# Row vectors spread by TensorE, an earlier third tile, turned tiles in two bank pairs, and the last pair's sums on VectorE, in a two-layer hybrid kernel

**Profiler page.** One profiled execution on the slowest core, in us unless ns is written; L12 is line 12 of the kernel. 1 busy time (PEld: TensorE's weight loads), 2 busy tenths in 40 slices (PEclk: granted clock), 3 DMA queues, 4 the chain that ended last, 5 costly groups with the idle time before them and its releaser, 6 DMA issues.

```text
span 1133.3 us, 15725 instructions; the slowest of 8 cores (1120.3 to 1133.3 us)
## 1 busy us (share of the span) xinstructions
PE 1086.8 (96%) x6252; PEld 956.3 (84%) x6252; DVE 763.1 (67%) x950; ACT 476.2 (42%) x702; POOL 313.8 (28%) x340
## 2 busy tenths in 40 slices
PE   5899899999999999999889999989998999999998
PEld 5898788888888888887668888889888999999996
DVE  3697989988988898877566778883444301424367
ACT  3873544444444443534344337461215212124355
POOL 2359335555455346110100003110004000301120
PEclk7999999999999999999989999999999999999999
DMA  9630364545555645447868876853328526988892
GB/s 262 220 131 19 103 157 101 165 108 137 143 131 135 145 129 163 107 127 233 244 154 247 260 220 185 255 186 98 109 80 286 198 75 188 334 278 267 295 303 83
DMA packets 71330, 200.02 MB, mean 177 GB/s; under 512 B 8344, under 2 KB 9752, under 8 KB 71256
## 3 DMA queue, kind: packets, MB, share of 16 engines
q1 hardware_dynamic: 51448, 140.50, 39.8%
q0 software_dynamic: 19808, 58.50, 19.6%
HBM read 162.01 MB, written 42.73 MB: 181 GB/s over the span
## 4 chain that ended last, share of the span: by engine, by line
PE 83%; DVE 7%; DMA 6%; ACT 2%; issue 1%; SPq 1%; POOL 0%; DVEq 0%; POOLq 0%; ACTq 0%
PE ps L960 21%; PE ps L962 21%; PE ps L961 21%; PE ps L1224 15%; DMA w_corner<-in_weights 3%; DMA x_edge<-in_x 1%; DVE ring_lo L1785 1%; PE ps L1019 1%; DMA h_f<-h_scratch 1%; PE ps L1266 1%; PE ps L996 1%; DVE y_st L1794 1%; DVE y_st L1799 1%; DVE a_lo L1811 1%; DVE w_lo L1756 1%
## 5 line engine op out<-in xcount | busy, mean ns | idle before, releaser
L960 PE MATMUL ps<-a_hi,w_hi 128*128 128x512 f32 (+1 forms) x416 | 149.7, 360 | 0.3 <-DVE w_lo L1756 0.3
L962 PE MATMUL ps<-a_hi,w_lo 128*128 128x512 f32 (+1 forms) x416 | 148.3, 356 | 0.0
L961 PE MATMUL ps<-a_lo,w_hi 128*128 128x512 f32 (+1 forms) x416 | 148.3, 356 | 0.0
L960 PE MATMUL ps<-ring_hi 128*128 128x512 f32 x308 | 121.9, 396 | 10.1 <-DVE ring_lo L1783 9.9
L961 PE MATMUL ps<-ring_lo,ring_hi 128*128 128x512 f32 x308 | 120.9, 393 | 0.0
L962 PE MATMUL ps<-ring_hi,ring_lo 128*128 128x512 f32 x308 | 120.9, 392 | 0.0
L1881 DVE SCALAR_TENSOR_TENSOR conv<-u_t,cols,conv 128x1023 f32<-128x1023 f32 x80 | 104.5, 1306 | 18.7 <-ACT conv L1503 17.2
L960 PE MATMUL ps<-t_hi,sum_hi 128*128 128x512 f32 x240 | 93.4, 389 | 0.0
L961 PE MATMUL ps<-t_lo,sum_hi 128*128 128x512 f32 x240 | 93.4, 389 | 0.0
L962 PE MATMUL ps<-t_hi,sum_lo 128*128 128x512 f32 x240 | 93.4, 389 | 0.0
L960 PEld LDWEIGHTS ps<-a_hi,w_hi 128*128 128x128 f32 x416 | 78.7, 189 | 12.0 <-issue 0.4
(11 more groups left out here) (296 smaller groups left out, 2586.4 us busy)
## 6 DMA issues: line engine op xcount, KB each, us to landing
w_raw<-in_weights SPq DMA_DIRECT2D x94, 512.0 KB, 4.8
raw_more<-in_weights SPq DMA_DIRECT2D x48, 512.0 KB, 7.9
sum_scratch<-conv POOLq DMA_DIRECT2D x66, 256.0 KB, 4.4
w_own<-in_weights SPq DMA_DIRECT2D x32, 512.0 KB, 7.0
w_raw<-sum_scratch SPq DMA_DIRECT2D x44, 256.0 KB, 4.1
w_raw<-in_weights SPq DMA_DIRECT2D x44, 256.0 KB, 4.8
w_raw<-g_scratch SPq DMA_DIRECT2D x33, 256.0 KB, 4.0
g_scratch<-conv POOLq DMA_DIRECT2D x11, 512.0 KB, 5.5
```

What stands on the lines that cost most here:

```text
L960: mm(dst, lhs[0], rhs[0], start=start, stop=False, skip_group_check=more)
L961: mm(dst, lhs[0], rhs[1], start=False, stop=False, skip_group_check=more)
L962: return mm(dst, lhs[1], rhs[0], start=False, stop=stop, skip_group_check=more)
```

**Old kernel.**

| what | value |
|---|---|
| time, median of three runs | 1130.98 us (1130.9 to 1134.45) |
| the profiled execution | 1135.14 us, span of its slowest core 1133.3 us |
| spans of the eight cores | 1120.3 to 1133.3 us |
| busy, of the span | TensorE 1086.8 us (96%), VectorE 763.1, ScalarE 476.2, GpSimd 313.8 |
| TensorE busy in 10 to 20 us | 0.07 of 10 us |
| granted clock of TensorE, 10:15, 15:20, 20:25, 25:30, 30:35, 35:40 us | 0.80, 0.50, 0.50, 0.84, 0.85, 0.81 |
| busy in 50 to 70 us: TensorE, VectorE, ScalarE, GpSimd | 20.0, 18.7, 17.7, 11.2 us |
| scaling of the edge table on VectorE (L1849), one low part on GpSimd (L746) | 4958 ns, 1274 ns |
| one project, mix and turn of a tile in the full-clock stretch | about 6.0 us of TensorE |

**Reference program.**

```python
def reference(x, ...):
    for layer in range(2):
        h = rms_norm(x, gains[0])
        m = pool_mixer(h, ...) if layer == 0 else retention(h, ...)
        x = x + rms_norm(m, gains[1])
        h = rms_norm(x, gains[2])
        f = conv_glu(h, ...)          # w_up, causal conv of width 3, silu(gate) * val, w_down
        x = x + rms_norm(f, gains[3])

def pool_mixer(h, w_groups, scale):
    # group g: trailing mean over POOL_WINDOWS[g] positions minus the token
    ...
    y = jnp.einsum('bsgc,gcd->bsgd', diff, w_groups).reshape(b, s, d)
    return y * scale
```

**Patch.** Three row vectors are loaded as one row each at the head of SyncE's queue, and TensorE spreads them over the partitions by a product with a row of ones; two are kept by ScalarE, one is read by VectorE from PSUM. The three broadcast loads on GpSimd's queue, and the wait between them, are gone. The root and table of the third tile stand ahead of the edge copy and of `pool_low(1)`. The last four turned tiles alternate between two pairs of PSUM banks, and VectorE's queue at the end of pooling is written out in another order. At the first block product of the up-projection some VectorE work changes places. The sums of the last pair of gated tokens are formed by VectorE (`sum_last_tokens`) and stored, without accumulating stores.

```diff
@@ -480,10 +481,14 @@
 
+        def first_turn_bank(t):
+            return 6 if t in (TH + 1, TH + 3) else 4
+
         def turn_bank(t):
             return (0, 2, 0, 2, 4, 6, 4, 6)[t]
 
         edge_psum = ps[:, 6:8, 0:KT // 2 * EDGE]
+        SCALE_BANK = 6
...
@@ -493,6 +498,7 @@
         EVEN_STORES, ODD_STORES = 5 * 16, 3 * 16
+        ALL_EVEN, ALL_ODD = EVEN_STORES * (KD - 1) + 2 * 16, ODD_STORES * (KD - 1) + 2 * 16
         PRODUCTS = 6
...
@@ -658,6 +664,12 @@
 
+            def first_row(ap):
+                return ap.rearrange("(o n) -> o n", o=1)
+
+            sp.dma_start(pool_scale_b[0:1, :], first_row(pool_scale)).then_inc(rows_in, 16)
+            sp.dma_start(gain_post[0:1, :], first_row(norm_gain[0, 1])).then_inc(rows_in, 16)
+            sp.dma_start(gain_pre[0:1, :], first_row(norm_gain[0, 2])).then_inc(rows_in, 16)
             maps = pool_w.rearrange("g (c p) n -> p (g c) n", p=P)
...
@@ -671,8 +683,8 @@
                     sp.dma_start(x_edge[:, :], last_rows).then_inc(edge_in, 16)
-                    sp.dma_start(edge_m[:, :], edge_tables).then_inc(edge_table_in, 16)
-                    sp.dma_start(small[:, :], small_tables).then_inc(small_in, 16)
+                    sp.dma_start(edge_m[:, :], edge_tables).then_inc(edge_in, 16)
+                    sp.dma_start(small[:, :], small_tables).then_inc(edge_in, 16)
             first_half, second_half = slice(0, HALF), slice(HALF, d)
...
@@ -686,11 +698,11 @@
                 elif product == 6:
-                    sp.wait_ge(sums_stored, 32 * k + 16)
+                    sp.wait_ge(sums_stored, 32 * k + (16 if k < KD - 1 else 32))
                 elif product == 7:
-                    sp.wait_ge(g_stored[0], EVEN_STORES * (k + 1))
+                    sp.wait_ge(g_stored[0], EVEN_STORES * (k + 1) if k < KD - 1 else ALL_EVEN)
                 elif product in (5, 4, 2):
-                    sp.wait_ge(g_stored[1], ODD_STORES * (k + 1))
+                    sp.wait_ge(g_stored[1], ODD_STORES * (k + 1) if k < KD - 1 else ALL_ODD)
                 else:
...
@@ -727,11 +739,6 @@
 
-            pool.dma_start(pool_scale_b[:, :], row(pool_scale)).then_inc(scale_in, 16)
-            pool.wait_ge(edge_in, 16)
-            pool.dma_start(gain_post[:, :], row(norm_gain[0, 1])).then_inc(gain_in, 16)
-            pool.dma_start(gain_pre[:, :], row(norm_gain[0, 2])).then_inc(gain_in, 16)
-
             def add(t, n, x_sb, y_sb):
...
@@ -785,12 +792,22 @@
                     if i == FT - 2:
-                        pool.wait_ge(slice_done, DOWN0 + LATE_STORES)
+                        return
                     pool.dma_start(sum_scr[3][j], src[:, half0]).then_inc(g_stored[0], 16)
                     pool.dma_start(sum_scr[1][j], src[:, half0]).then_inc(g_stored[0], 16)
                     pool.dma_start(sum_scr[2][j], src[:, half1]).then_inc(g_stored[0], 16)
                     pool.wait_ge(g_stored[0], EVEN_STORES * j + 64)
                     pool.dma_start(sum_scr[3][j], src[:, half1], accum_op=ALU.add).then_inc(g_stored[0], 16)
+                    return
+                if i == FT - 1:
+                    even, odd = conv[0][:, 1, :], conv[1][:, 1, :]
+                    pool.wait_ge(sums_made, sums_by(TOKEN_SUMS_STEP - 1) + 1)
+                    pool.wait_ge(slice_done, DOWN0 + LATE_STORES)
+                    pool.dma_start(sum_scr[2][j], odd[:, half0]).then_inc(sums_stored, 16)
+                    pool.dma_start(sum_scr[4][j], odd[:, half1]).then_inc(sums_stored, 16)
+                    pool.dma_start(sum_scr[3][j], even[:, half1]).then_inc(g_stored[0], 16)
+                    pool.dma_start(g_scr[i], src).then_inc(g_stored[1], 16)
+                    pool.dma_start(sum_scr[1][j], even[:, half0]).then_inc(g_stored[1], 16)
                     return
...
@@ -997,7 +1015,7 @@
 
-            FIRST_IDLE, SECOND_IDLE, X2_IDLE = 11, 5, 16
+            FIRST_IDLE, SECOND_IDLE, X2_IDLE = 9, 6, 16
...
@@ -1045,12 +1063,25 @@
 
+            def spread(row, bank):
+
+                for n in range(2):
+                    last = mm(ps[:, bank + n, :], ones[0:1, :], row[0:1, n * HALF:(n + 1) * HALF], start=True, stop=True)
+                last.then_inc(rows_spread, 1)
+
             pe.wait_ge(eps_done, 1)
             keep_busy(FIRST_IDLE, 5)
+            pe.wait_ge(rows_in, 48)
+            spread(pool_scale_b, SCALE_BANK)
+            spread(gain_post, 4)
             pool_mix(0)
+            spread(gain_pre, 2)
+            pe.wait_ge(gain_kept, 1)
             keep_busy(SECOND_IDLE, 5)
+            pe.wait_ge(gain_kept, 2)
             pool_project(0)
-            pe.wait_ge(small_in, 16)
+            pe.wait_ge(edge_in, 48)
+            pe.wait_ge(pw_scaled, G)
             mix_edges()
...
@@ -1068,9 +1099,13 @@
                 if 0 <= t < TT:
-                    if t >= 1:
+                    if t == TH + 1:
+                        pe.wait_ge(yn_done, TT)
+                    elif t > TH + 1:
+                        pe.wait_ge(a_done, t - 1)
+                    elif t >= 1:
                         pe.wait_ge(a_done, t)
-                    transposes(t, y_stp[:, t % 4, :], 4)
+                    transposes(t, y_stp[:, t % 4, :], first_turn_bank(t))
             for q in (2, 3):
...
@@ -1466,19 +1501,25 @@
 
+            def spread_gain(gain, count, bank):
+                act.wait_ge(rows_spread, count)
+                run(gain[:, :], pair(bank), ACT.Copy).then_inc(gain_kept, 1)
+
             first_root(0)
+            spread_gain(gain_post, 2, 4)
             pool_high(0)
+            spread_gain(gain_pre, 3, 2)
             for g in range(G):
                 ks = slice(g * GC, (g + 1) * GC)
                 act.wait_ge(pw_scaled, g + 1)
                 run(pw_hi[:, ks, :], pw_raw[:, ks, :], ACT.Copy).then_inc(pw_hi_done, 1)
-            act.wait_ge(edge_in, 16)
+            act.wait_ge(edge_in, 48)
             pool_root(x_edge[:, :], stat[:, 1, 6:8], edge_root)
             first_root(1)
+            first_root(2)
             act.wait_ge(edge_mixed, 1)
             run(edge[:, :, :].rearrange("p (b k) n -> p b (k n)", b=2), edge_psum, ACT.Copy).then_inc(edge_done, 1)
             pool_high(1)
-            first_root(2)
             for m in range(1, TT + 4):
...
@@ -1755,10 +1796,26 @@
 
+            def sum_last_tokens():
+
+                half0, half1 = slice(0, HALF), slice(HALF, SEQ)
+                even, odd = conv[0][:, 0, :], conv[1][:, 0, :]
+                sum1, sum3 = conv[0][:, 1, half0], conv[0][:, 1, half1]
+                sum2, sum4 = conv[1][:, 1, half0], conv[1][:, 1, half1]
+                dve.wait_ge(mult_done, FT)
+                chain.mark(tt(sum1, even[:, half0], odd[:, half0], ALU.add))
+                chain.mark(tt(sum3, even[:, half0], even[:, half1], ALU.add))
+                chain.wait(1)
+                chain.mark(tt(sum2, even[:, half1], sum1, ALU.add))
+                chain.wait()
+                tt(sum4, odd[:, half1], sum2, ALU.add).then_inc(sums_made, 1)
+
             def make_sums(n):
 
                 product, k = down_step(n)
                 raw = raw_of(DOWN0 + n)
+                if n == TOKEN_SUMS_STEP:
+                    sum_last_tokens()
                 if difference_made(n):
...
@@ -1832,12 +1889,12 @@
             dve.wait_ge(cols_in, 16)
-            dve.wait_ge(scale_in, 16)
+            dve.wait_ge(rows_spread, 1)
             for g in range(G):
                 dve.wait_ge(pw_in[g * GC // (KT // 2)], 16)
                 for k in range(g * GC, (g + 1) * GC):
                     ins = stt(out=pw_raw[:, k, :], in0=pw_raw[:, k, :], scalar=gain_first[:, k:k + 1],
-                              in1=pool_scale_b[:, g * GW:(g + 1) * GW], op0=ALU.mult, op1=ALU.mult)
+                              in1=pair(SCALE_BANK)[:, g * GW:(g + 1) * GW], op0=ALU.mult, op1=ALU.mult)
                 ins.then_inc(pw_scaled, 1)
...
@@ -1845,32 +1902,45 @@
             chain.wait()
-            dve.wait_ge(edge_table_in, 16)
+            dve.wait_ge(edge_in, 48)
             dve.tensor_scalar(edge_mix[:, :], edge_m[:, :], stat[:, 2, 6:7], None, ALU.mult).then_inc(edge_scaled, 1)
             scale_table(1)
+            scale_table(2)
             pool_low(1)
-            scale_table(2)
-
-            for m in range(1, TT + 5):
-                u = m - 2
-                if 0 <= u < TT:
-                    if u == 0:
-                        dve.wait_ge(gain_in, 32)
-                    if u >= 4:
-                        dve.wait_ge(tr_done, u - 3)
-                    norm_y(u, pair(2 + 4 * (u % 2)), y_stp[:, u % 4, :])
-                u = m - 5
-                if 0 <= u < TT:
-                    take_transposes(u, 4)
-                if 1 < m < TT:
-                    pool_low(m)
+
+            def first_norm_y(u):
+                if u == 0:
+                    dve.wait_ge(gain_kept, 2)
+                if u >= 4:
+                    dve.wait_ge(tr_done, u - 3)
```

(72 more changed lines are left out.)

**Outcome.** Change in run time: -0.47%.

The changed kernel takes 1127.86 us (median of nine runs, 1123.13 to 1149.5) against 1131.92 us before; the ratio is 0.9953, with a 95% interval of 0.9935 to 0.9971, so about 5.3 us are gone. The comparisons leave out executions that a lower clock on some cores made clearly longer, and of the profile with the sums alone only cores 0 to 3 are read for that reason. The profiled execution took 1126.65 us, its slowest core, core 0, 1124.8 us (1111.5 to 1124.8 by core).

What follows compares the result with a forecast made beforehand. TensorE was taken to be busy nearly throughout, so only its waits could be won: 9 us start, 2.5 turns and 4.5 down-projection make 16, plus 1 for the block product. Forecast 1114 us, between 1106 and 1123.

Steps and rivals of the forecast that it cites:

- the down-projection's long wait: TensorE's 5.2 us wait for ring_lo, put on the last pair's accumulating stores; plain stores were to save 4.5 us.
- the spreading: At the start, row vectors spread by TensorE; 2 us charged for later first loads and ScalarE copies, nothing for TensorE.
- The start: Up to the edge products: TensorE's 10.8 us wait for pw_lo goes, mix_edges starts about 6 us earlier; counted 9 us.
- with these loads gone, pw_lo follows the scaled weights: At the start, without GpSimd's broadcast loads waiting for x_edge, pw_lo comes earlier and tile 0's projection precedes the edge rows.
- The third tile: In pooling's start, an earlier table gives back the 3.2 us wait; its mix runs nearer 1.8 than 3.55 us.
- The turns: At the end of pooling, turns wait 3.4 us for a_lo; two pairs of banks should save 2.5 us.
- The reordered first block product: At the up-projection's first block product, the new order was to give 1 us.

**Why the prediction was wrong.**

The direction was right; 17 us were forecast and 5.3 us came. By the medians over half of this gain comes from one small part, the root and the table of the third tile moved up: alone in the kernel before it gave a ratio of 0.9967, and with it taken out of the changed kernel the ratio was 0.9979 instead of 0.9953. Two steps of the forecast failed above all: the down-projection's long wait was put on the wrong cause (4.5 us forecast, none came), and the spreading was counted as free on TensorE, though it took the place of the wait that it removed. In turn:

- **The down-projection, forecast 4.5 us, brought nothing.** The step that failed is the cause of the long wait. The prediction put a wait of 5.2 us on a chain of accumulating stores for the last pair of token sums. The chain of waits had the load of the corner weights (the weights for a difference) there: 10.08 us before, 11.13 us in the changed kernel, which no longer accumulates those sums in DRAM. The stores did hold SyncE's queue for 7.9 to 11.6 us on every core, but TensorE waited for that on three cores only, 1.2 to 2.3 us. The 5.2 us were also one core in one execution; the longest wait of the other seven was 1.3 to 2.3 us. With nothing but the sums moved to VectorE in the kernel before, the ratio was 1.0023 (0.9987 to 1.0059). The sums did not fall into idle time either: TensorE on all eight cores of the changed kernel waits a new 1.3 us for them. Three kernels with the new sums took 221.3 to 222.8 us for the down-projection (means of the eight cores), three with the old stores 219.3 to 221.6 us, so the part saves nothing and may cost a little. Why the corner load is slow there stays open.

- **The start, forecast 9 us, brought 6.3 us to the last projection of pooling.** The mechanism was right: GpSimd's wait for the edge rows held up pw_lo, the low parts of the pooling weights. With nothing but its two gain loads moved behind pw_lo in the kernel before, the edge products started 5.1 us earlier and the ratio was 0.9961. What failed is the step "with these loads gone, pw_lo follows the scaled weights". In the change the spreading took the place of the wait: TensorE spreads a third vector after the first mix, ScalarE must copy it before it makes pw_hi, and so pw_lo started only 1.9 us earlier (6.8 us with the two loads moved alone), and the edge products 2.1 us, where 6 were forecast. I had charged 2 us for loads and copies and nothing for TensorE, as if its idle time were free; but it stood first in a queue that the chain went through.

- **The spreading was dearer still at half clock.** On core 0 the granted clock fell from full to half between 6 and 10 us, with TensorE busy without a gap on one-row products, and a vector then took 3.78 us instead of 1.98. The Trainium skill, "FP8 and Floating Point Precision", section "TensorE Precision Notes", says that true FP32 makes four passes through the array; by that, 1024 columns at 2.4 GHz are an estimate of 1.7 us, and the trace agrees with 1.72 us at full clock from the start of one vector to the start of the mix behind it (15.90 to 17.62 us on one core of a run that spread with 128 rows). Two cores had fallen to half clock too (0.50 to 0.53 from 10 to 12 us) but were back at full clock for the last vector, and started the edge products at 22.4 and 22.7 us; the two that were slow in all three vectors started them at 27.5 us. Why the clock fell stays open: in a run that spread with 128 rows it rose during the spreading, but that run also spread later.

- **Taking the spreading away is not enough.** With the vectors on broadcast loads again in the changed kernel, pw_lo started 4.9 us earlier, but the last projection 2 us later: the next loads landed later, and the third root, moved ahead of the edge copy, waited 3.6 us for its table on one core. So in that run the two good orders, pw_lo early and the third root early, do not simply add. The two moves alone put together into the kernel before were not run.

- **The third tile was put at 5 us (a wait of 3.2 us and a mix at half clock) and was worth 3.6 us alone.** The wait went, and this mix and the one ahead of it took 4.2 us together instead of 5.5 to 5.7 us. But in the kernel with this part alone the next mix waits a new 1.1 us for a low part (a_lo) on every core, which the sum had left out.

- **The turns, forecast 2.5 us, brought 1.2 us.** The wait for the low parts of 3.4 us went, but 1.5 us now wait for the normed rows: VectorE, which makes them, is busy for over 4.9 of each 5 us from 65 to 80 us on core 0, so the two pairs of banks shift the wait to it. Another 0.9 us now wait for VectorE's low part of the token sums, ahead of the first block product. This part was not run alone.

- **The reordered first block product, forecast 1 us, brought about 1.6 us in the up-projection**: a wait of 4.0 us became two, of 0.5 and 2.7 us. Where the rest comes from is not shown, and this part was not run alone either.

These stages add up to 8.3 us on the average core of one execution of each kernel, the measured ratio to 5.3 us. The slowest cores of these two executions differ by 8.5 us (1133.3 and 1124.8 us), so the 3 us do not lie between the average and the slowest core. The execution of the kernel before that was profiled took 1135.14 us, 3.2 us more than the median of 1131.92 us: one pair of executions is not the median. Starts now differ by 5.1 us between cores (64.9 to 70.0 us for the last projection) instead of 3.7, but the slowest core was not a late one: it reached its last projection at 66.7 us and lost its time in the down-projection, 228.2 us against a mean of 222.4 us, as did the slowest core before, with 227.3 us against 221.6 us.

**What to carry to other kernels.**

Before a wait is counted as gain, ask what the change puts into the same queues in its place, and lay out the new chain with its own durations, at the clock that the engine will have there. A wait seen on the slowest core of one execution is first compared with the other cores; what only one of them shows is not a term of the sum. And a wait is put on the load that the chain names, not on the nearest long one: here SyncE's 9.8 us for the stores stood close to TensorE's 5.2 us and did not cause them.

**What was not expected of the hardware.**

On core 0 of the changed kernel the granted clock of TensorE fell from 1.00 to 0.50 between 6 and 10 us while the engine was busy in every slice, on one-row FP32 products; in a run that did the same spreading later, with 128 rows, it rose from 0.50 to 1.00 between 16 and 20 us. On cores 3 and 5 of the changed kernel each vector and the first mix took 3.6 to 3.8 us, as at half clock elsewhere, though the records of both give a granted clock of 1.00 from 4 to 22 us; durations are the safer witness.

VectorE scaled the edge table in 4958 ns while GpSimd made pw_lo in four instructions, and in 453 ns when GpSimd was done:

```profile
L1849 DVE TENSOR_SCALAR edge_mix<-edge_m,stat 128x448 f32<-128x448 f32 x1 | 5.0, 4958 | 0.0
```

```profile
L1848 DVE TENSOR_SCALAR edge_mix<-edge_m,stat 128x448 f32<-128x448 f32 x1 | 0.5, 453 | 0.0
```

The first is the kernel before, core 5, the second the one with the gain loads behind pw_lo, core 3 (groups of instructions: busy us, mean ns, idle before). The Trainium skill, "SBUF — State Buffer", section "SBUF: two separate sides", says that the two engines share a port pair which one of them holds for a whole instruction. The two rows agree with it in that one engine waits for the other; but the long one lasted from 19.7 to 24.7 us, over all four of GpSimd's instructions (19.5 to 24.4 us, 1266 to 1275 ns each), so VectorE did not get in between them. In the changed kernel, where the scaling began beside the third of the four, it took 0.92 to 0.93 us on six cores.
